# Keeping the last instead of the first of an expert's two uses, with the table of dropped coefficients in two parts

**Trace summary.** How to read it: one execution, slowest core, us unless ns; L and a number is a source line. 1 busy time by engine, 2 the same in 40 slices (tenths; PEclk the granted TensorE clock), 3 DMA queues, 4 the chain that set the end, 5 groups by cost and what they waited for, 6 DMA issues and landing times.

```text
span 787.6 us, 7732 instructions; the slowest of 8 cores (782.0 to 787.6 us)
## 1 busy us (share of the span) xinstructions
PE 606.8 (77%) x2844; PEld 314.4 (40%) x2844; DVE 308.1 (39%) x810; ACT 185.4 (24%) x491; POOL 205.4 (26%) x137
## 2 busy tenths in 40 slices
PE   3999969788799999978868555465640799978876
PEld 1544523333356654433325444354540733322211
DVE  2011010111012110111658998679999852322201
ACT  0110100111112001002204999940870100000001
POOL 3000000000000000000224468749486245433310
PEclk9999988999999999999976755565575799999998
DMA  8999999999999999999999999999999779999992
GB/s 278 336 341 347 332 338 347 343 337 337 340 343 345 338 333 344 342 339 327 344 342 333 341 330 341 346 337 323 339 322 352 263 243 344 340 339 332 335 334 86
DMA packets 37064, 257.03 MB, mean 326 GB/s; under 512 B 5379, under 2 KB 5507, under 8 KB 6019
## 3 DMA queue, kind: packets, MB, share of 16 engines
q1 hardware_dynamic: 18514, 132.29, 49.6%
q0 software_dynamic: 18432, 123.99, 46.2%
q10 hardware_dynamic: 80, 0.26, 0.2%
HBM read 266.24 MB, written 0.52 MB: 339 GB/s over the span
## 4 chain that ended last, share of the span: by engine, by line
DMA 42%; PE 33%; DVE 12%; ACT 11%; issue 2%; SPq 0%; POOLq 0%; ACTq 0%
DMA w_raw<-weights 28%; DMA raw_slots<-peer_v,v_idx 13%; PE ps_g L929 9%; PE ps_g L915 7%; DVE raw_slots L841 6%; PE ps_g L1159 5%; ACT dist L480 5%; ACT ob L487 3%; DVE ps_x L709 2%; PE ps_t L939 2%; DVE z_slot L841 2%; PE ps_x L989 2%; ACT oa L483 2%; PE ps_s L969 2%; PE ps_t L1124 1%
## 5 line engine op out<-in xcount | busy, mean ns | idle before, releaser
L929 PE MATMUL ps_g<-w_raw,op 128*64 128x512 f32 x512 | 125.1, 615 | 28.7 <-DMA w_raw<-weights 27.4
L318 POOL DMA_INDIRECT z_slot<-peer_u,idx x18 | 33.7, 1871 | 404.7 <-DVE idx L693 371.4
L841 DVE SCALAR_TENSOR_TENSOR raw_slots<-raw_slots,n 128x2048 f32<-128x2048 f32 x41 | 93.2, 2293 | 7.8 <-DMA raw_slots<-peer_u,idx 7.7
L318 POOL DMA_INDIRECT raw_slots<-peer_u,idx x41 | 83.6, 2040 | 16.3 <-issue 12.1
L1159 PE MATMUL ps_g<-raw_slots,foldc 128*64 128x512 f32 x320 | 74.8, 600 | 14.9 <-DMA raw_slots<-peer_v,v_idx 14.7
L929 PEld LDWEIGHTS ps_g<-w_raw,op 128*64 128x64 f32 x512 | 33.9, 139 | 88.9 <-issue 51.1
L915 PE MATMUL ps_g<-w_raw,xg 128*128 128x512 f32 x128 | 59.1, 622 | 12.2 <-DMA w_raw<-weights 12.2
L323 POOL DMA_INDIRECT raw_slots<-peer_v,v_idx x40 | 45.9, 1147 | 69.8 <-PE ps_g L1159 52.1
L939 PEld LDWEIGHTS ps_t<-cst,ysb 128*128 128x128 f32 x304 | 37.6, 194 | 33.2 <-issue 30.8
L825 DVE SCALAR_TENSOR_TENSOR ps_x<-iota,ab,ps_x 128x128 f32<-128x128 f32 x64 | 18.6, 353 | 78.7 <-PE ps_x L1130 78.7
L361 ACT ACTIVATE ysb<-ps_g 128x512 f32<-128x512 f32 x20 | 11.9, 597 | 153.8 <-PE ps_g L929 153.8
(11 more groups left out here) (195 smaller groups left out, 776.9 us busy)
## 6 DMA issues: line engine op xcount, KB each, us to landing
w_raw<-weights SPq DMA_DIRECT2D x120, 1024.0 KB, 34.1
memf<-mem_f SPq DMA_DIRECT2D x1, 2048.0 KB, 36.7
x_fm<-x_win SPq DMA_DIRECT2D x1, 1024.0 KB, 7.3
poolw<-pool_w SPq DMA_DIRECT2D x1, 1024.0 KB, 28.1
keyf<-keys SPq DMA_DIRECT2D x1, 1024.0 KB, 28.4
raw_slots<-peer_u,idx POOLq DMA_INDIRECT x41, 25.4
raw_slots<-peer_v,v_idx POOLq DMA_INDIRECT x40, 23.2
z_slot<-peer_u,idx POOLq DMA_INDIRECT x18, 21.2
```

Source lines behind the costliest of these rows:

```text
L318: pool.indirect_dma_start(slot[n % SLOTS], None, peer_u, bass.IndirectOffsetOnAxis(ap=idx[:, i, k:k + 1], axis=0)).then_inc(rows_in[n % SL ...
L841: dve.scalar_tensor_tensor(rows, rows, 1.0, n3[:, :], ALU.mult, ALU.mult, accum_out=dots[:, i, k:k + 1]).then_inc(dot_ok, 1)
L929: ins = pe.matmul(bank[half, :], a, w, start=j == 0 and n < 2, stop=last and n >= 2)
```

**Timings so far.**

| what | before |
| --- | --- |
| time, median of 3 runs | 791.41 us (791.28 to 792.11) |
| the profiled execution: its time, and the span of its slowest core (core 6) | 789.52 us, 787.6 us |
| spans of the 8 cores | 782.0 to 787.6 us |
| TensorE (PE) busy | 606.8 us (77%) |
| VectorE (DVE) busy | 308.1 us (39%) |
| read from HBM over the span | 266.24 MB, 339 GB/s |
| of it by the GpSimd queue (the gathers, u and v) | 123.99 MB in 18432 packets |
| chain of waits, share of the span | DMA 42%, PE 33%, DVE 12%, ACT 11% |

**Reference program.**

```python
def peer_experts(n, idx, gates, u_table, v_table):
    ...
        ue = jnp.take(u_table, ib, axis=0)
        a = jax.nn.gelu(jnp.einsum('td,thkd->thk', xb, ue), approximate=False)
        a = a * gb.astype(xb.dtype)
        ve = jnp.take(v_table, ib, axis=0)
        return jnp.einsum('thk,thkd->td', a, ve)
```

**Patch.** Of an expert's two uses the later one (in the order of the tiles) is now kept, and the earlier one dropped. A kept use in tiles 0 to 31 then has its dropped partner in tiles 0 to 31 too. So the table of dropped coefficients is held in two parts, `tab[:, 1]` from the uses of tiles 0 to 31 and the new `tab2` from those of tiles 32 to 63; lookups for tiles 0 to 31 read the first part only, the others add both in PSUM. `seconds` of the first sets stand earlier in VectorE's order, two of them between the last u tiles, and the second half of the table is built between the folds (ahead of v tiles 16 and 20).

```diff
--- before.py
+++ after.py
@@ -159,6 +159,7 @@
     r_r = region(KB)
     r_row = at("r_row", [P, M], F32, r_r)
     tab = at("tab", [P, 2, P], F32, r_r)
+    tab2 = at("tab2", [P, P], F32, region(4 * P))
     iota = at("iota", [P, P], F32, region(4 * P))
     pcol = at("pcol", [P, 2], F32, region(32))
 
@@ -524,10 +525,12 @@
             gelu_gate(1)
             for s in range(SETS // 2):
                 gone_sums(s)
+            act.wait_ge(cb_used, HALF)
+            act.activation(tab[:, 1], ps_t[0][:, 0:P], ACT.Copy).then_inc(tab_ok, 1)
             gelu_gate(2)
             gelu_gate(3)
-            act.wait_ge(cd_used, TILES // 2)
-            act.activation(tab[:, 1], ps_t[0][:, 0:P], ACT.Copy).then_inc(tab_ok, 1)
+            act.wait_ge(cd_used, HALF)
+            act.activation(tab2[:, :], ps_t[1][:, 0:P], ACT.Copy).then_inc(tab_ok, 1)
 
             act.activation(fsum[:, 6:7], cst[:, C_ONE:C_ONE + 1], ACT.Sqrt)
             for b in range(2):
@@ -716,10 +719,10 @@
                 dve.scalar_tensor_tensor(expert[:, u], ab[:, 0, u], float(NK), ab[:, 1, u], ALU.mult, ALU.add)
                 link(dve.tensor_tensor(other[:, u], both[:, u], own[:, u], ALU.subtract))
                 dve.tensor_copy(token_u[:, u], other[:, u])
-                dve.tensor_tensor(dropped[:, u], other[:, u], own[:, u], ALU.is_lt)
-                link(dve.tensor_tensor(kept[:, u], other[:, u], own[:, u], ALU.is_gt))
-                dve.scalar_tensor_tensor(dropped[:, u], other[:, u], float(ONE) - 0.5, dropped[:, u], ALU.is_ge, ALU.mult)
-                dve.scalar_tensor_tensor(kept[:, u], other[:, u], float(2 * ONE) - 0.5, kept[:, u], ALU.is_lt, ALU.mult)
+                dve.tensor_tensor(dropped[:, u], other[:, u], own[:, u], ALU.is_gt)
+                link(dve.tensor_tensor(kept[:, u], other[:, u], own[:, u], ALU.is_lt))
+                dve.scalar_tensor_tensor(dropped[:, u], other[:, u], float(2 * ONE) - 0.5, dropped[:, u], ALU.is_lt, ALU.mult)
+                dve.scalar_tensor_tensor(kept[:, u], other[:, u], float(ONE) - 0.5, kept[:, u], ALU.is_ge, ALU.mult)
                 link(dve.tensor_scalar(token_u[:, u], token_u[:, u], TOK - 1, None, ALU.bitwise_and))
                 link(dve.tensor_copy(token[:, u], token_u[:, u]))
                 dve.scalar_tensor_tensor(v_idx[:, u], dropped[:, u], float(NE), expert[:, u], ALU.mult, ALU.add).then_inc(vix_ok, 1)
@@ -856,19 +859,24 @@
                 if n == 60:
                     twins(1)
                     split(2)
+                if n in (61, 62):
+                    seconds(n - 61)
 
                 if n in (3, 4, 5):
                     (best_keys, best_pairs, expert_numbers)[n - 3](2)
                 if n in (9, 10, 11):
                     (best_keys, best_pairs, expert_numbers)[n - 9](3)
 
+            seconds(2)
+            coefficients(PAIRS - 1)
+            split(PAIRS - 1)
+            seconds(3)
             for n in range(HALF, HALF + TOPK):
                 gone_sum(n)
-            coefficients(PAIRS - 1)
-            split(PAIRS - 1)
+            seconds(4)
             for n in range(HALF + TOPK, TILES):
                 gone_sum(n)
-            for s in range(SETS):
+            for s in range(5, SETS):
                 seconds(s)
 
             dve.wait_ge(gfin_ok, 2)
@@ -1121,13 +1129,20 @@
                     else:
                         pe.wait_ge(cd_ok, n - HALF + 1)
                         b, used = ob_c2[:, n % TOPK], cd_used
-                    pe.matmul(ps_t[0][:, 0:P], oa[:, n], b, start=n == 0, stop=n == TILES - 1).then_inc(used, 1)
+                    pe.matmul(ps_t[n // HALF][:, 0:P], oa[:, n], b, start=n % HALF == 0, stop=n % HALF == HALF - 1).then_inc(used, 1)
 
             def second_lookups(s):
                 if s >= 3:
                     pe.wait_ge(c2_ok, s - 2)
+
+                early = s < SETS // 2
+                if s == SETS // 2:
+                    pe.wait_ge(tab_ok, 3)
                 for n in range(FOUR * s, FOUR * s + FOUR):
-                    ins = pe.matmul(ps_x[s % 3][:, n % FOUR * P:n % FOUR * P + P], oat[:, n], tab[:, 1], start=True, stop=True)
+                    at_key = ps_x[s % 3][:, n % FOUR * P:n % FOUR * P + P]
+                    ins = pe.matmul(at_key, oat[:, n], tab[:, 1], start=True, stop=early)
+                    if not early:
+                        ins = pe.matmul(at_key, oat[:, n], tab2[:, :], start=False, stop=True)
                 ins.then_inc(c2_ps, 1)
 
             pe.wait_ge(oat_ok, SETS)
@@ -1140,8 +1155,6 @@
             gone_table(1)
             for s in range(13, SETS):
                 lookups(s)
-            gone_table(2)
-            gone_table(3)
             pe.wait_ge(tab_ok, 2)
             pe.wait_ge(lk_ok, TILES)
             for s in range(3):
@@ -1149,6 +1162,8 @@
             for n in range(TILES):
                 i, k, m = n // TOPK, n % TOPK, TILES + n
                 if k % FOUR == 0:
+                    if n in (4 * FOUR, 5 * FOUR):
+                        gone_table(n // FOUR - 2)
                     pe.wait_ge(fc_ok, n // FOUR + 1)
                     if n // FOUR + 3 < SETS:
                         second_lookups(n // FOUR + 3)
```

**Predicted.** The prediction took DMA at about 340 GB/s and the sum of bytes to bound the kernel. 10 us lost before, 7 after, 1 gained at the end: some 4 us less, 787.5 us, range 781.5 to 792.5.

**After the run.** Change in run time: -0.53%.

The changed kernel takes 786.32 us (median of 4 runs, 785.15 to 788.65) against 791.76 us (791.28 to 792.49) for the kernel before beside it: 5.4 us less at the medians. The ratio is 0.9947, with a 95% interval of 0.9924 to 0.9970, or 4.2 us (2.4 to 6.0).

The account below looks back on a forecast made before the run.

Parts of the forecast that it names:

- The hole of before: After the gather at 614.12 us, until the first v fold: 10 us of transfer lost, which the change would fill.
- The light early tiles: The first 11 v tiles become about 26% lighter, 0.8 us each; the transfer backlog shrinks about 6 us by 609 us.
- The hole of after: Once the backlog runs dry, around the last u dot products: three small holes of 2 to 2.6 us, some 7 us.
- The delayed dot products: Two `seconds` of 2.7 us each delay the last two dot products and the next gathers to 613 and 618 us.
- The folds keep ahead of the transfers: Later v folds, 7.02 us for four tiles, 8.1 with lookups, outpace transfers even with the table's second half between.
- The end: Same sum of bytes; fuller last tiles land more evenly, saving perhaps a microsecond or two, counted as 1 us.

**Why the prediction was right.**

**The main cause.** Before the change, GpSimd had no free slot for 16.95 us after the gather behind the last dot product of u, until a v tile was folded, and the fold stood behind the whole table of dropped coefficients. The transfers otherwise run at about 340 GB/s, and what they fall short of that rate is called lost here, in microseconds at full rate: 9.9 us around this wait, in the mean of the cores. The change takes the part of the table that comes from tiles 32 to 63 off the path of the first folds (before, its matmuls alone held TensorE for 10.58 us on the slowest core); the prediction speaks of the table of tiles 0 to 31 there, but that part is what the first folds still wait for. The first fold starts at 615.8 us instead of 629.3 on the slowest core of each profile, at 607 to 616 instead of 627 to 629 over all cores, and the loss falls to 5.1 us. The prediction had the first fold at about 611 us; 612 is the mean. That this is the cause the runs show: with the new order and the split table alone, the earlier use still kept (a kernel that leaves out the coefficients of pairs which span the two halves), the time was 0.9926 of before (0.9901 to 0.9950), within the intervals no worse than the whole change (0.9947), and the loss 1.2 us; with the later use kept alone it was slower, 1.0082 (1.0052 to 1.0111). The swap is the price that makes the order possible, since only then do the first 32 tiles need nothing from the others.

The Trainium skill says in "DMA: Bandwidth & Descriptors", section "Anatomy of one DMA — SWDGE (gpsimd) path", that the DMA engines do not wait on semaphores and that a wait happens on the issuing sequencer. The trace agrees: GpSimd sat 16.95 us with TensorE as releaser, and the transfers ran out behind it (184 and 191 GB/s over 20 us).

**The hole of before, forecast as 10 us of lost transfer.** Right: 9.9 us in the mean (8.5 to 10.7).

**The light early tiles.** The prediction said that keeping the later use makes the first 11 v tiles about 26% lighter, so that their backlog runs dry. Right: gathering the dropped rows of these tiles all the same moved 3.09 MB more, 27% of the tiles' rows, and closed the remaining hole on every core with all else in place. Under the old order, keeping the later use brought the loss in the hole to 9.9 to 18.3 us on the four cores whose granted clock was as before.

**The hole of after, forecast as 7 us.** The place was right, the mean size too large: 5.5 to 8.4 us on five cores, but about 1.0 on the other three, 5.1 in the mean. It is a race between the transfers, which run dry at about 610 us, and VectorE, which frees the slots. On core 5, which has almost no hole, the gathers behind the last three dot products went out at 604.1, 608.9 and 613.7 us, on core 0 (7.7 us lost) at 610.0, 614.9 and 619.7: six microseconds decide. The prediction read one core and took it for all.

By the two readings at hand the hole costs less time than the transfer lost in it. The three cores without a hole lost 8.1 to 9.2 us from 740 us to their last fold, the other five 4.2 to 8.0; so the five lost 6.5 us more in the hole, but only 3.7 more in all by their last fold. And filling the hole with 9.1 us of extra rows made the kernel 6.6 us slower (some 2.4 either way by the intervals), not 2; with them more was lost at the end (9.5 us instead of 6.8 in the mean). The hole's exact price stays open.

**The delayed dot products.** The prediction counted the two sets of `seconds` that now lie between the last dot products, 2.7 us each, among what opens the hole. The delay is there (the three gathers behind these dot products go out 4.82 us apart, before 2.52 and 2.21), but it was not saved by moving both sets behind the last dot product: GpSimd then waited 6.35 us for the first fold instead, the loss in the hole was 6.8 us in the mean, and the time 0.9950 (0.9917 to 0.9983) of before, not told apart from the whole change (0.9947).

**The folds keep ahead of the transfers.** Right. The second half of the table held GpSimd for 5.47 and 7.13 us around tiles 16 and 20, but the transfers had a backlog and ran at 335 to 346 GB/s in each ten microseconds from 640 to 700 us on the slowest core. The first four folds took 8.66 us there instead of 7.02. The 1.6 us lie in the first tile, which took 3.58 us where the next took 1.88: the granted clock was 0.53 from 615.7 to 619.3 us, near the lower of its two levels (1.2 GHz), and 1.00 (2.4 GHz) after it, and in the five microseconds to 615 TensorE had been busy for 1.30. The Trainium skill, "TensorE: Matmul & The Clock Gate", section "What's actually happening", says that the throttled state is the default and activity releases it; the trace agrees.

**The end, forecast as 1 us less.** Right. Fuller last tiles land one by one: the last group of folds is one tile, 1.96 us, on all cores, where it was 5.2 us in the mean before. But the transfers thin out ahead of it, so that from 740 us to the end of the last fold the loss falls only from 7.3 to 6.8 us, by 0.5. Beside the new order alone, the whole change loses 3.9 us more in the hole (5.1 for 1.2) and 4.2 us less at the end (6.8 for 11.0); as far as the traces show, that is why the two can hardly be told apart by time.

**The sum.** 10 - 7 + 1 = 4 us were forecast; 5.4 us were measured at the medians, 4.2 by the ratio. In the means of the cores the traces give 9.9 - 5.1 + 0.5 = 5.3, less 0.3 lost between 660 and 740 us. The mis-sized term is the hole of after (5.1 for 7). The time is that of the slowest core, which such means only approach; that the forecast came so near while the hole was counted on one core is in part luck.

**What to carry to other kernels.**

Where transfers set the end, look for the stretch in which they run below their rate, and for what holds the slots: work that only the later tiles need can be taken off the path of the first. Rows left out of early tiles and rows left out of late tiles are the same bytes, but not always the same time (under the old order 0.8% apart): light early tiles drain the backlog just before a stall, light late ones leave the folding bunched at the end. Count a hole on all cores, since a few microseconds of phase between two engines can open or close it, and count on to the last piece of work, since part of what is saved in a hole can be lost again at the end.

**What was not expected of the hardware.**

Core 5 ran the same program as core 0 and lost 1.1 us in the hole where that lost 7.7: the cores of one execution differ by six microseconds in when VectorE is done with the u rows, while they had nearly the same number of bytes still to move (55.3 and 55.1 MB between 600 and 776 us). Why the cores differ in this was not tried. Yet core 5 ended only 1.7 us before core 0 (spans of 780.3 and 782.0 us). A gathered row that is put out of bounds still leaves a packet: the GpSimd queue counts 18432 packets with 124.05 MB and with 127.14 MB, and between these two the packets under 512 B fall from 5372 to 4995, by just the 377 rows.
